# Sharing the copies of the turned scores between two engines in a windowed attention

## What was changed

The copy of the second head's four tiles moves from ScalarE to VectorE, where it stands between the far and the near scores of step d+1. The first head's copy stays on ScalarE. Of the two copies of fifth tiles, both on VectorE before, the first head's moves to ScalarE, where it stands after the exponentials of step d+1; the second head's stays on VectorE. The counter of these copies becomes two, one for each head, and TensorE's waits follow.

```diff
--- before.py
+++ after.py
@@ -1354,7 +1354,7 @@
         turned = [st.counter("att_turned", N), st.counter("att_turned_second", N)]
         turned_5 = st.counter("att_turned_fifth", 2 * fifths[N])
         copied = [st.counter("att_copied", N), st.counter("att_copied_second", N)]
-        copied_5 = st.counter("att_copied_fifth", 2 * fifths[N])
+        copied_5 = [st.counter("att_copied_fifth", fifths[N]), st.counter("att_copied_fifth_second", fifths[N])]
         weighed = st.counter("att_weighed", N)
         summed = st.counter("att_totalled", PAIRS)
         inverted = st.counter("att_summed", PAIRS)
@@ -1402,7 +1402,7 @@
                         if d:
                             pe.wait_ge(copied[h].handle, copied[h].at(d))
                         if fifths[d]:
-                            pe.wait_ge(copied_5.handle, copied_5.at(2 * fifths[d] - 1 + h))
+                            pe.wait_ge(copied_5[h].handle, copied_5[h].at(fifths[d]))
                         for j in range(4):
                             last = nc.tensor.transpose(ps_t[h][:, j * P:(j + 1) * P], s[:, d % 3, h, j * P:(j + 1) * P], core.ident[:])
                         last.then_inc(turned[h].handle, 1)
@@ -1416,8 +1416,8 @@
                     n, i = step[d]
                     for h in range(2):
                         pe.wait_ge(copied[h].handle, copied[h].at(d + 1))
-                    if fifth[i]:
-                        pe.wait_ge(copied_5.handle, copied_5.at(2 * fifths[d + 1]))
+                        if fifth[i]:
+                            pe.wait_ge(copied_5[h].handle, copied_5[h].at(fifths[d + 1]))
                     if i == 0 and d:
                         pe.wait_ge(finished.handle, finished.at(n))
                     kts = key_tiles(i)
@@ -1474,12 +1474,15 @@
                         nc.vector.tensor_tensor_reduce(s[:, d % 3, h, CTX:CTX + w], ps_near[h][:, 0:w], band[:, (lo - i + 1) * P:(hi - i + 1) * P], -1.0,
                                                        part[:, d % 2, h:h + 1], ALU.add, ALU.min, top[:, n, i, h:h + 1]).then_inc(topped.handle, 1)
 
-                def copy_fifth(d):
+                def copy(d):
+                    dve.wait_ge(turned[1].handle, turned[1].at(d + 1))
                     if d >= 2:
                         dve.wait_ge(weighed.handle, weighed.at(d - 1))
-                    for h in range(2):
-                        dve.wait_ge(turned_5.handle, turned_5.at(2 * fifths[d] + h + 1))
-                        nc.vector.tensor_copy(pt[:, d % 2, h, 4 * P:5 * P], ps_t[h][:, 0:P]).then_inc(copied_5.handle, 1)
+                    nc.vector.tensor_copy(pt[:, d % 2, 1, 0:4 * P], ps_t[1][:]).then_inc(copied[1].handle, 1)
+
+                def copy_fifth(d):
+                    dve.wait_ge(turned_5.handle, turned_5.at(2 * fifths[d + 1]))
+                    nc.vector.tensor_copy(pt[:, d % 2, 1, 4 * P:5 * P], ps_t[1][:, 0:P]).then_inc(copied_5[1].handle, 1)
 
                 def invert(n):
                     dve.wait_ge(raised.handle, raised.at(2 * LT * (n + 1)))
@@ -1501,6 +1504,8 @@
                 for d in range(N):
                     if d + 1 < N:
                         bias_far(d + 1)
+                    copy(d)
+                    if d + 1 < N:
                         bias_near(d + 1)
                     if fifth[d % LT]:
                         copy_fifth(d)
@@ -1524,11 +1529,14 @@
                         last.then_inc(sinks_raised.handle, 1)
 
                 def copy(d):
+                    act.wait_ge(turned[0].handle, turned[0].at(d + 1))
                     if d >= 2:
                         act.wait_ge(weighed.handle, weighed.at(d - 1))
-                    for h in range(2):
-                        act.wait_ge(turned[h].handle, turned[h].at(d + 1))
-                        nc.scalar.copy(pt[:, d % 2, h, 0:4 * P], ps_t[h][:]).then_inc(copied[h].handle, 1)
+                    nc.scalar.copy(pt[:, d % 2, 0, 0:4 * P], ps_t[0][:]).then_inc(copied[0].handle, 1)
+
+                def copy_fifth(d):
+                    act.wait_ge(turned_5.handle, turned_5.at(2 * fifths[d + 1] - 1))
+                    nc.scalar.copy(pt[:, d % 2, 0, 4 * P:5 * P], ps_t[0][:, 0:P]).then_inc(copied_5[0].handle, 1)
 
                 def keep_spread(n):
                     act.wait_ge(spread.handle, spread.at(n + 1))
@@ -1539,6 +1547,8 @@
                     copy(d)
                     if d + 1 < N:
                         exp(d + 1)
+                    if fifth[d % LT]:
+                        copy_fifth(d)
                     if d % LT == 0 and d:
                         keep_spread(d // LT - 1)
                 keep_spread(PAIRS - 1)
```

## What the kernel has to compute

```python
q_l, k_l = apply_rope_2(q_l, cos, sin), apply_rope_2(k_l, cos, sin)
...
def block_attention(xs):
    q_b, k_b, v_b, m_b = xs
    s_ctx = jnp.einsum('bqgrd,bkgd->bgrqk', q_b, k_c).astype(F32) * scale
    s_loc = jnp.einsum('bqgrd,bkgd->bgrqk', q_b, k_b).astype(F32) * scale
    s_loc = jnp.where(m_b, s_loc, NEG_INF)
    p = sink_softmax(jnp.concatenate([s_ctx, s_loc], axis=-1), sink).astype(v_b.dtype)
    return (jnp.einsum('bgrqk,bkgd->bqgrd', p[..., :n_ctx], v_c)
            + jnp.einsum('bgrqk,bkgd->bqgrd', p[..., n_ctx:], v_b))

o_l = lax.map(block_attention, (q_blocks, band(k_l), band(v_l), band_mask))
y_lat = o_l.swapaxes(0, 1).reshape(B, L, SW_HQ * SW_HD) @ w_out
```

## Baseline

| what | value |
| --- | --- |
| time, median of 3 runs (lowest to highest) | 3092.82 us (3092.48 to 3099.75) |
| profiled execution, own time / span | 3092.82 us / 3091.0 us |
| windowed attention in the span | 2324 to 2446 us |
| busy in these 122 us: PE, DVE, ACT | 119.65, 73.55, 91.86 us |
| granted TensorE clock there; DMA share | 1.00; 0.01 |
| starts of the transposes (L1407) of i = 1, 2, 3, 0, 1 in the middle of the stage | 2361.04, 2364.52, 2368.22, 2371.76, 2375.96 us |

### Profiler output for the unedited kernel

The page is one execution under the profiler, slowest core; times in us unless marked ns, Lnnn a source line. Parts: engine busy times, 40 slices in busy tenths (PEclk is TensorE's granted clock), DMA queues, the critical chain, the costliest instruction groups (busy, mean ns, idle before and its releaser), DMA issues. The chain is left out here.

```text
span 3091.0 us, 37278 instructions
## 1 busy us (share of the span) xinstructions
PE 2762.8 (89%) x15384; PEld 1691.0 (55%) x15384; DVE 1205.4 (39%) x2260; ACT 686.7 (22%) x1426; POOL 20.1 (1%) x27
## 2 busy tenths in 40 slices
PE   8988999998998989867699999999889969888886
PEld 7756687885575767655553333333667745222223
DVE  5455433334355657475611111111646561111113
ACT  4344233332110101110311111111417621110111
POOL 0000000000000000000000000000010000000000
PEclk9998999998999999978799999999899979999998
DMA  4330422225010201010259999998340024999994
GB/s 175 140 127 8 157 82 109 85 106 182 28 51 1 78 0 41 24 55 0 110 209 374 350 345 336 344 335 317 114 191 32 24 88 195 408 427 428 428 425 189
DMA packets 55145, 550.17 MB, mean 178 GB/s; under 512 B 8103, under 2 KB 18727, under 8 KB 22088
## 3 DMA queue, kind: packets, MB, share of 16 engines
q1 hardware_dynamic: 54984, 547.93, 45.7%
HBM read 545.81 MB, written 2.10 MB: 177 GB/s over the span
## 5 line engine op out<-in xcount | busy, mean ns | idle before, releaser
L2637 PE MATMUL experts_pg_l<-ring,moe_xe_l 128*64 128x512 f32 x1024 | 270.3, 606 | 43.2 <-DMA ring<-in_moe_gu 37.9
L2822 DVE SCALAR_TENSOR_TENSOR residual<-experts_psc,mod,residual 128x512 f32<-128x512 f32 (+1 forms) x138 | 96.1, 699 | 450.0 <-PE experts_psc L2711 374.0
L2637 PE MATMUL experts_pu_l<-ring,moe_xe_l 128*64 128x512 f32 x1024 | 264.4, 594 | 0.0
L2662 PE MATMUL experts_py_l<-ring,experts_turn_l 128*64 128x512 f32 x992 | 227.9, 601 | 28.9 <-DMA ring<-in_moe_down 27.6
L1847 PE MATMUL hyena_lat<-normed,ring 128*128 128x512 f32 x384 | 173.2, 605 | 8.5 <-PEq L414 7.2
L2637 PEld LDWEIGHTS experts_pg_l<-ring,moe_xe_l 128*64 128x64 f32 x1024 | 63.7, 136 | 173.3 <-issue 104.8
L2662 PEld LDWEIGHTS experts_py_l<-ring,experts_turn_l 128*64 128x64 f32 x992 | 66.5, 137 | 167.8 <-issue 120.9
L2637 PEld LDWEIGHTS experts_pu_l<-ring,moe_xe_l 128*64 128x64 f32 x1024 | 74.5, 137 | 146.1 <-issue 146.1
L1847 PEld LDWEIGHTS hyena_lat<-normed,ring 128*128 128x128 f32 x384 | 73.4, 193 | 95.0 <-issue 93.9
L2814 DVE TENSOR_TENSOR experts_y_low<-experts_py_l,experts_y_whole 64x512 fp32r<-64x512 f32 x64 | 44.1, 689 | 203.0 <-ACT experts_y_whole L2772 109.0
L2803 DVE SCALAR_TENSOR_TENSOR experts_hid_l<-experts_act_l,moe_gate_rows,experts_pu_l 128x512 f32<-128x512 f32 x32 | 23.9, 748 | 240.8 <-ACT experts_act_l L2755 240.8
(11 more groups left out here) (540 smaller groups left out, 4995.0 us busy)
## 6 DMA issues: line engine op xcount, KB each, us to landing
ring<-in_moe_gu SPq DMA_DIRECT2D x128, 2048.0 KB, 10.1
ring<-in_moe_down SPq DMA_DIRECT2D x62, 2048.0 KB, 9.9
ring<-in_ada_w SPq DMA_DIRECT2D x24, 2048.0 KB, 7.9
ring<-in_w_up SPq DMA_DIRECT2D x8, 2048.0 KB, 7.8
ring<-in_w_down SPq DMA_DIRECT2D x8, 2048.0 KB, 7.7
ring<-in_hy_w_in SPq DMA_DIRECT2D x4, 2048.0 KB, 8.3
ring<-in_w_in SPq DMA_DIRECT2D x3, 2048.0 KB, 15.3
hyena_win<-table_window SPq DMA_DIRECT2D x4, 1536.0 KB, 7.5
```

The costliest lines, as they stand in the source:

```text
L2637: last = nc.tensor.matmul((pg_l, pu_l)[m][64 * half:64 * half + 64, :], xe_l[:, e, k, :], w[:, kk, m, FH * half:FH * (half + 1)], start=(k ...
L2662: last = nc.tensor.matmul(py_l[64 * half:64 * half + 64, :], turn_l[:, c, i, :], columns(c, FH * half, FH), start=(f == 0), stop=(f == KD ...
L2822: nc.vector.scalar_tensor_tensor(out=x[:, d, c0:c0 + n], in0=banks[bank][:, 0:n], scalar=gate[j][:, d:d + 1], in1=x[:, d, c0:c0 + n], op0= ...
```

## Expected

TensorE was taken to bound the windowed stage; a new loop across engines loses 8 x 1.4 + 7 x 0.8 = 17 us, nothing hiding it, giving 3110 us, range 3099 to 3127 (slower 0.81).

## On the chip

Slower: a run takes 0.62% more time than it did.

The changed kernel took 3114.45 us (median of 4 runs, 3112.69 to 3114.82) against 3095.49 us for the kernel before beside it: a ratio of 1.0062, 95% interval 1.005 to 1.0076. It is 19 us slower. All 16 executions of the changed kernel lie between 3111.70 and 3121.58 us. The profiled execution took 3116.6 us with a span of 3114.8 us.

The account below looks back on a forecast made before the run.

Parts of the forecast that it names:

- TensorE sets the pace, and shorter copies free nothing: Windowed stage: TensorE busy 119.65 of 122 us; halving ScalarE's copies takes nothing off its path, since they were slack.
- The loop from i = 1 to i = 2 takes 4.46 us where TensorE needed 3.48: Windowed stage: copy 0.69, near scores and exponentials 2.39, fifth copy 0.29, transposes 1.09 us; 1.0 us lost.
- The end of a pair adds 0.8 us: Windowed stage: at a pair's end finish and far scores run ahead of VectorE's copy; 0.8 us more, seven times.
- From i = 2 to 3 the loop takes 4.1 us and loses 0.4: Windowed stage: rows narrower by 128, about 0.3 us less; loop 4.1 against 3.70 us, 0.4 lost.
- Not slower, if TensorE's own work still ends last in nearly every step: Windowed stage, rival: near 3092 us if loops are predicted some 0.5 us a step too long; faster 0.04, same 0.15.

## Looking back

### Why the prediction was right, with one term too small

The forecast was 3110 us, between 3099 and 3127, with 17 us lost in the windowed attention; 3114.45 us were measured, with 19.7 us lost there. A step here is the distance from the transposes of one block of queries to those of the next; each pair of heads has four blocks, i = 0 to 3.

The main cause is a loop through three engines that the new order closes. VectorE's copy of the second head stands ahead of the near scores, waits for TensorE's transposes, and so delays the exponentials; ScalarE's fifth copy, put behind those exponentials, then holds back the next transposes. TensorE loses 19.7 us in the windowed stage (142.8 us against 123.1). With only the order changed, so that the copy followed the near scores, the stage gave back 15.8 of these; with only the fifth copy put back on VectorE, 11.2; with both, 16.1, and the time was 3096.21 us, not to be told from the kernel before.

- **TensorE sets the pace, and shorter copies free nothing.** Right in the middle of the stage. Before, its transposes came 3.48, 3.70, 3.54 and 4.20 us after one another, and the steps without a new wait kept that length after the change (3.51 and 4.20 us). In the run that undid both orders ScalarE still had half of its large copies less to do, and only the first two steps of the stage became shorter, by 0.34 and 0.14 us. Matmul busy time shows the pace poorly, since it grew with the waiting: the same 1248 matmuls of the stage count 120.0 us before and 124.3 after. The Trainium skill, page Perfetto Trace Analysis, section Identifying the Most-Contended Engine, holds matmul busy time a poor measure of how near TensorE is to its limit and points to the busy share of weight loads. The traces agree: the weight loads' busy time did not grow (90.39 us in 122 before, 88.60 in 140.5 after), and their share fell from 74% to 63%.
- **The loop from i = 1 to i = 2 takes 4.46 us where TensorE needed 3.48.** Right: in the one pair with no finish (the multiplication of a pair's output by its inverse sums) ahead of it, it took 4.41 us. Near scores and both exponentials took 2.38 us (2.39 expected). The copy lasted 0.68 to 0.69 us as expected, although that price was read from a TENSOR_SCALAR and not from a copy, but only 0.61 us passed until the next instruction started; the fifth copy took 0.24 us (0.29 expected from VectorE's) and began 0.10 us ahead of the exponentials' recorded end. The sum left out the hand-overs between engines, 0.15 us from the fifth copy to the transposes and some 0.04 from the transposes to the copy. That these errors nearly cancel is luck.
- **The end of a pair adds 0.8 us.** Right: 5.19 against 4.41 us, 0.78.
- **From i = 2 to 3 the loop takes 4.1 us and loses 0.4.** This term was too small: 4.42 us, a loss of 0.72. The step that failed is the reading of ScalarE's list: for i = 3 the two small exponentials of the sinks (0.47 us) stand between the large exponentials and the fifth copy and put it off by 0.38 us (2376.68 to 2377.06 us of the span). This is read from the timeline; no run moved them. In all eight pairs these steps lost 6.3 us where 3.2 were forecast.
- **What the sum left out, and why it came close.** The first step of the stage took 3.80 us against 2.64, a loss of 1.2 us for which the sum had no term. The steps from i = 1 to 2 lost 12.5 us in all, not the 13.6 forecast: in the first pair the kernel before took 3.85 us itself, and the other seven lost 1.71 us each, not 1.8. So 12.5, 6.3 and 1.2 us, less 0.2 gained from i = 3 to 0, make up the stage's loss; an overshoot in one term hid part of the shortfall in the others.
- **Not slower, if TensorE's own work still ends last in nearly every step.** It did not in two of the four steps of each pair (5.19 and 4.42 us against 3.48 and 3.70); the weight loads of its transposes waited 27.1 us for the exponentials, against 6.6 before. It does hold for three of the four steps in the two kernels with the copy behind the near scores, 3098.13 and 3096.21 us.
- **What the prediction did not say: the two links cost far more together than the sum of each alone.** Take the four kernels in which VectorE makes the second head's copy. With the copy behind the near scores and both fifth copies on VectorE the stage is 126.7 us. Only the fifth copy moved behind ScalarE's exponentials adds 0.3 us (127.0); only the copy moved ahead of the near scores adds 4.9 (131.6); both add 16.1 (142.8). The reading that fits: while the near scores are in time, the exponentials end before TensorE comes to the next transposes (the fifth copy ended 0.6 us ahead of them), so that an entry behind the exponentials costs nothing; once they are late, all that stands behind them counts in full. And with both ScalarE copies of four tiles kept, the fifth copy behind the exponentials alone lengthened the stage by 4.9 us: there ScalarE's list leaves no such room.
- **What was not the main cause: VectorE's load.** The kernel in which VectorE made all of the second head's copies and all fifth copies, but behind the near scores, had a stage of 126.7 us; its 3.6 us over the kernel before lie at the ends of pairs (4.08 against 3.48 us from i = 1 to 2, seven times, less 0.5 us gained in the first two steps).

VectorE was busy for 90.07 of 140.5 us and still the one that made others wait: the near scores of one step were done at 2367.91 us of the span and were taken up at 2370.36 us, behind work that waited for another engine. The Trainium skill, page Perfetto Trace Analysis, section Tensor Engine Instruction (MATMUL, LD_WEIGHTS), says that ScalarE's and VectorE's queues are strictly first in, first out. The trace agrees: in those 2.45 us VectorE idled until 2368.34 us for finish's input and then ran finish, far scores and copy as the program has them, with the near scores ready.

### What to carry to other kernels

Before work is moved to an idle engine, look where in that engine's list it will stand, what it waits for, and who waits for the entries behind it; follow the ring round to the engine that sets the pace and compare its length with that engine's step. Here an instruction that waits for the pace-setting engine belonged behind the entries whose inputs were already there: two places later, the same copy cost 15.8 us less. Read the list for every kind of step, since small entries that come once in a while (the end of a pair, the exponentials of the sinks) stand in the ring too, and expect that two added links can cost more together than the sum of each alone, as they did here (16.1 us against 0.3 and 4.9).

### What the runs showed of the hardware

A copy of 128x128 float32 out of PSUM took 0.24 us on ScalarE against 0.29 us on VectorE, and one of 128x512 took 586 ns against 691 ns; on VectorE the next instruction started 0.61 us after the start of the large copy, so that a chain through it is 0.08 us shorter than its duration says. With TensorE waiting in two of every four steps, the granted clock of the stage stayed at 1.00.
